# Decoder block on one core: aligned regions, eight row buffers, a tile-by-tile last norm and an earlier start of the gate products

## The chip, the cores and the metric

One core of a Trainium2 chip runs the whole program. The metric is the device time of one execution in microseconds (us); the time before is the median of 3 runs.

## What is computed

The reference is a decoder block on 512 tokens of width 2048: a norm, one wide input projection, two token mixers (spatial gating, gated linear attention), a gated merge, an output projection, and then a channel mixer (PEER) that picks, per token and head, 16 of 16384 experts. Only the last part and the final norm are touched by the change in more than their addresses.

```python
q = (hf @ w_query).reshape(T, PEER_HEADS, 2, PEER_HALF)
s = jnp.einsum('thpd,hpkd->thpk', q, sub_keys)
...                                   # top 16 of 128 + 128 keys, top 16 of their 256 sums
gate = jax.nn.softmax(best, axis=-1)
def block(args):
    u = jnp.take(expert_u, ib, axis=0)
    act = jnp.einsum('td,thkd->thk', hb, u)
    wgt = gb * jax.nn.gelu(act, approximate=False)
    vv = jnp.take(expert_v, ib, axis=0)
    return jnp.einsum('thk,thkd->td', wgt, vv)
...
return rmsnorm(x, g_final)            # x = x + peer(...)
```

## The kernel before

All weights come through one stream of 432 **units** of 1 MB. For each unit SyncE loads `raw` (two slots), ScalarE rounds it to `high` (`high_part`), GpSimd subtracts to get `low` (`low_part`), and TensorE multiplies: every product is made of three float32r matmuls, high by high, high by low and low by high. `high_part` of unit n waits for `unit_done` of unit n-2, `low_part` follows it, and TensorE's unit n waits for that `low_part`. GpSimd's queue is in order, so what stands between two `low_part`s on it delays TensorE when it takes too long.

The PEER part treats the tokens in two ways. Tiles 0 to 2 (384 tokens, `DENSE_T = 3`) are computed **densely** against all 16384 experts: 128 units of activations (the experts' stage, 48 matmuls of 384 columns per unit, `column`), then 128 units of the value product (36 matmuls of 512 columns per unit: 4 experts' groups by 3 tiles by 3, in groups of 12 for one tile). Tile 3 (128 tokens, 128 slots each) is done **sparsely**: `fetch` gathers one row of `expert_u` (later `expert_v`) per token with an indirect DMA on GpSimd's queue into one of 4 buffers `fetched`, and VectorE takes a dot product with it (`dot`), or adds it with a weight (`weighted`). `rows_used` counts the buffers given back; the fetch of slot s waits for slot s-4. `dots_by(unit)` and `sums_by(unit)` say how many slots are to be done by a unit, and both GpSimd and VectorE follow them: GpSimd fetches up to `dots_by(n) + 3` behind `low_part` n, VectorE takes the dots below `dots_by(n + 2)` in its iteration n.

For the dense tiles the gates of the picked experts have to be spread over all 16384: 48 **gate steps**. VectorE makes three one-hot tensors for 8 tokens (`gate_rows`: hit1, rows, hit2), TensorE multiplies them in 16 short matmuls (L1812), ScalarE copies the result out and stores it. `gate_rows` waits on `step_mm` for the gate step before it. The first `LEAD = 24` units of the experts' stage have no gate step; behind them TensorE transposes the slots, ScalarE copies them (`slots_kept`), VectorE makes the list of rows (`slot_i`, `listed_done`), and from there on each second unit is followed by a gate step. VectorE's loop runs `for n in range(LEAD, ETILES, 2)`, and each of its iterations begins with `gate_rows`.

At the end VectorE adds each finished 128x512 block of the value product to `xa` (L1498). ScalarE squares and sums, takes a root (`last_root`), and `final_norm` on VectorE inverts it and scales the whole tile by the inverse and `gfin` (L1524, 128x2048); ScalarE issues the stores. The order on both engines is: everything of tile 3, then the squares of tiles 0 to 2, then one norm after the other.

Addresses are given by hand. SBUF's first free byte in this program is 2145. `region_x` (x_high, x_low), then `raw`, `high`, `low`, `xa`, `xb`, a small region with the identity, and `region_c` follow one another; `region_c` holds, in the value product, the stationary operands `a_high` and `a_low`, and in the gate steps the one-hot tensors. All offsets within the regions that matmuls use are multiples of 512 bytes.

Of the kernel before, what the change touches and what calls it, by code (L numbers as in the profile page):

```python
# [30 lines left out]
P = 128  # L31
T = 512
D = 2048
# [26 lines left out]
ROW_BUFS = 4  # L60

# [3 lines left out]
LEAD = 24  # L65
TRAIL = ETILES - LEAD - 2 * STEPS * STAGES
# [73 lines left out]
def program(nc, x, weights, g_mix, g_ffn, g_final, w_s_t, b_s, ln_g, ln_b, w_up, b_alpha, norm_g,  # L140
            keys_t, g_ffn_row, expert_u, expert_v, out):
    with ExitStack() as ctx:
        place = [nc.sbuf_base + 31 & ~31]
# [22 lines left out]
        small = room(2.15625)  # L166
# [3 lines left out]
        class Region:  # L170
# [33 lines left out]
        bn = c("bn", [P, TT, NB, 6])  # L204
        mean_var = c("mean_var", [P, TT, 2])
# [14 lines left out]
        sgu_sum = c("sgu_sum", [P, T])  # L220

# [69 lines left out]
            region_x + 24 * 1024, region_x + 56 * 1024, region_c + 24 * 1024, region_c + 32 * 1024))]  # L291
# [6 lines left out]
        gfin = at("gfin", [P, D], F32, region_x + 32 * 1024)  # L298

# [85 lines left out]
        rows_in = [sem(f"rows_in{b}") for b in range(ROW_BUFS)]  # L385
# [13 lines left out]
        sparse_done = sem("sparse_done")  # L399

# [26 lines left out]
        def _(pool):  # L427
# [50 lines left out]
            fetches = Count()  # L478

            def fetch(table, slot):  # L480

                n = fetches.next()
                if n > ROW_BUFS:
                    pool.wait_ge(rows_used, n - ROW_BUFS)
                b = (n - 1) % ROW_BUFS
                nc.gpsimd.indirect_dma_start(  # L486
                    fetched[b][:], None, table,
                    bass.IndirectOffsetOnAxis(slot_i[:, slot:slot + 1], 0)).then_inc(rows_in[b], 16)

            fetched_u, fetched_v = 0, 0  # L490
            for n in range(ETILES):
                low_part((n + 1) % 2)
                if n == LEAD:
                    pool.wait_ge(listed_done, 1)
                if n >= LEAD:
                    while fetched_u < SLOTS and fetched_u < dots_by(n) + ROW_BUFS - 1:
                        fetch(expert_u, fetched_u)
                        fetched_u += 1
            assert fetched_u == SLOTS
            for n in range(ETILES):  # L500
                low_part((n + 1) % 2)
                while fetched_v < SLOTS and fetched_v < sums_by(n) + ROW_BUFS - 1:
                    fetch(expert_v, fetched_v)
# [4 lines left out]
        def _(act):  # L508
# [414 lines left out]
            ins.then_inc(slots_kept, 1)  # L923

# [15 lines left out]
            def stage_units(s, half, used=True, before=True):  # L940

                index = s * (2 * STEPS) + LEAD
# [33 lines left out]
            for n in range(TRAIL):  # L976
                if n < PIECES // 2:
                    keep_stage(STAGES - 1, 1, 2 * n)
                    keep_stage(STAGES - 1, 1, 2 * n + 1)
                if n == 3:  # L980
# [3 lines left out]
                if n == 4:  # L984
                    load_pair(1, 1)
                if n == 6:
# [17 lines left out]
            for j in range(2):  # L1004
                act.wait_ge(act_stored[j], stored[j].now())
# [909 lines left out]
```

## Time and profile before

| | us |
|---|---|
| median of 3 runs (4363.61 to 4365.28) | 4364.68 |
| the profiled execution, its own time | 4362.68 |
| its span, first to last instruction | 4360.9 |
| TensorE busy | 4299.3 (99%) |
| GpSimd busy | 2410.7 (55%) |
| VectorE busy | 1972.6 (45%) |
| ScalarE busy | 1284.4 (29%) |
| experts' stage, first unit to first unit of the value product | 2083 to 3248 |
| value product | 3248 to 4336 |

The busy shares are of the span. The mean granted TensorE clock is 0.997 of full speed. A time "at 2297.51" is counted in us from the first instruction.

### The profile page before, as it was taken

How to read it: one execution, taken by the hardware profiler on the slowest of the kernel's cores; microseconds unless marked ns; L12 is line 12 of the kernel's file. 1: busy time of each engine (PE TensorE's matmuls, PEld its weight loads, DVE VectorE, ACT ScalarE, POOL GpSimd, SP SyncE). 2: the span in 40 equal slices, each digit the busy share in tenths (PEclk: the TensorE clock that was granted, in tenths of full speed). 3: DMA queues.
4: the chain of work that ended last, by engine and by line, in shares of the span. 5: the costliest groups of instructions: out<-in, count | busy, mean ns of one | idle time of the engine just before them, and what ended most of it. 6: DMA issues, size and time to landing. Idle time of an engine off the chain costs nothing.

```text
span 4360.9 us, 52577 instructions
## 1 busy us (share of the span) xinstructions
PE 4299.3 (99%) x20777; PEld 3701.7 (85%) x20777; DVE 1972.6 (45%) x2359; ACT 1284.4 (29%) x1108; POOL 2410.7 (55%) x705
## 2 busy tenths in 40 slices
PE   8999999999999999999999999999999999999997
PEld 7888888777787888888999999999997777777776
DVE  2010045111112022058917777777736666666663
ACT  4322222233233122232343333333332222222222
POOL 3444433333343444433557777777767777777773
PEclk9999999999999999999999999999999999999998
DMA  4233322222223333222447888888887877778773
GB/s 164 96 120 120 120 101 87 87 87 77 87 87 143 120 111 118 96 87 87 143 144 277 314 309 310 304 315 304 310 305 285 312 309 309 306 304 317 304 293 115
DMA packets 201730, 859.55 MB, mean 197 GB/s; under 512 B 16784, under 2 KB 98768, under 8 KB 111312
## 3 DMA queue, kind: packets, MB, share of 16 engines
q1 hardware_dynamic: 62928, 458.26, 29.0%
q0 software_dynamic: 36864, 268.45, 15.7%
q10 hardware_dynamic: 101888, 132.23, 8.5%
q8 instruction: 25, 0.41, 0.0%
q14 instruction: 25, 0.20, 0.0%
HBM read 795.96 MB, written 62.91 MB: 197 GB/s over the span
## 4 chain that ended last, share of the span: by engine, by line
PE 95%; POOL 2%; DVE 1%; ACT 1%; issue 1%; DMA 0%; ACTq 0%; SPq 0%; DVEq 0%; POOLq 0%
PE bank L1552 17%; PE bank L1554 17%; PE bank L1553 17%; PE bank L1576 16%; PE bank L1836 7%; PE bank L1840 7%; PE bank L1838 7%; POOL low L455 2%; PE bank L1812 2%; DVE wide L1455 1%; PE wide L1729 0%; PE wide L1721 0%; POOL fetched L486 0%; PE wide L1596 0%; PE wide L1786 0%
## 5 line engine op out<-in xcount | busy, mean ns | idle before, releaser
L455 POOL TENSOR_TENSOR low<-raw,high 128x2048 fp32r<-128x2048 f32 x432 | 2044.0, 4732 | 1815.7 <-ACT high L526 1815.2
L526 ACT ACTIVATE high<-raw 128x2048 fp32r<-128x2048 f32 x432 | 828.0, 1917 | 2564.6 <-PE bank L1554 1436.9
L1552 PE MATMUL bank<-x_high,high 128*128 128x384 f32 (+1 forms) x3808 | 1377.9, 362 | 6.6 <-POOL low L455 6.6
L1554 PE MATMUL bank<-x_high,low 128*128 128x384 f32 (+1 forms) x3808 | 1370.6, 360 | 0.0
L1553 PE MATMUL bank<-x_low,high 128*128 128x384 f32 (+1 forms) x3808 | 1370.0, 360 | 0.0
L1552 PEld LDWEIGHTS bank<-x_high,high 128*128 128x128 f32 x3808 | 715.6, 188 | 76.8 <-issue 8.2
L1554 PEld LDWEIGHTS bank<-x_high,low 128*128 128x128 f32 x3808 | 715.3, 188 | 69.0
L1553 PEld LDWEIGHTS bank<-x_low,high 128*128 128x128 f32 x3808 | 715.5, 188 | 68.1
L1836 PE MATMUL bank<-high,a_high 128*128 128x512 f32 x1536 | 607.5, 395 | 8.5 <-POOL low L455 8.5
L1840 PE MATMUL bank<-high,a_low 128*128 128x512 f32 x1536 | 608.7, 396 | 0.0
L1838 PE MATMUL bank<-low,a_high 128*128 128x512 f32 x1536 | 605.4, 394 | 0.0
L1498 DVE TENSOR_TENSOR xa<-bank,xa 128x512 f32<-128x512 f32 x384 | 263.1, 689 | 402.7 <-PE bank L1840 400.1
L1576 PE MATMUL bank<-high,x_high 128*128 128x512 f32 x1024 | 402.4, 393 | 0.7 <-ACT alow_t L602 0.7
L1576 PE MATMUL bank<-low,x_high 128*128 128x512 f32 x1024 | 400.8, 391 | 0.0
L1576 PE MATMUL bank<-high,x_low 128*128 128x512 f32 x1024 | 400.4, 391 | 0.0
L1836 PEld LDWEIGHTS bank<-high,a_high 128*128 128x128 f32 x1536 | 288.3, 188 | 82.7 <-issue 8.9
L1443 DVE SCALAR_TENSOR_TENSOR fetched<-fetched,wide 128x2048 f32<-128x2048 f32 x128 | 289.5, 2280 | 134.4 <-DMA fetched<-expert_u,slot_i 134.4
L1838 PEld LDWEIGHTS bank<-low,a_high 128*128 128x128 f32 x1536 | 288.3, 188 | 71.2
L1840 PEld LDWEIGHTS bank<-high,a_low 128*128 128x128 f32 x1536 | 288.3, 188 | 69.6
L1455 DVE SCALAR_TENSOR_TENSOR wide<-fetched,slot_w,wide 128x2048 f32<-128x2048 f32 x127 | 298.1, 2347 | 1.5
L1431 DVE TENSOR_TENSOR rows<-hit,gate_t 128x1024 f32<-128x1024 f32 x48 | 256.5, 5343 | 1.7
L1576 PEld LDWEIGHTS bank<-high,x_high 128*128 128x128 f32 x1024 | 192.2, 188 | 46.7 <-issue 5.9
(196 smaller groups left out, 2716.2 us busy)
## 6 DMA issues: line engine op xcount, KB each, us to landing
raw<-weights SPq DMA_DIRECT2D x433, 1024.0 KB, 4.8
act_dram<-act_out ACTq DMA_DIRECT2D x128, 192.0 KB
retrieved_dram<-stage ACTq DMA_DIRECT2D x48, 512.0 KB
act_in<-act_dram ACTq DMA_DIRECT2D x32, 768.0 KB
gates_in<-retrieved_dram ACTq DMA_DIRECT2D x32, 768.0 KB
gates_dram<-sgu_act ACTq DMA_DIRECT2D x32, 256.0 KB, 2.1
gate_in<-gates_dram ACTq DMA_DIRECT2D x32, 256.0 KB, 2.6
xa<-x SPq DMA_DIRECT2D x4, 1024.0 KB, 8.2
```

The lines of the kernel that those rows point to most:

```text
L455: nc.gpsimd.tensor_tensor(low[:, slot, :], raw[:, slot, :], high[:, slot, :].bitcast(F32), ALU.subtract).then_inc(low_done, 1)
L526: nc.scalar.activation(high[:, slot, :], raw[:, slot, :], ACT.Copy).then_inc(high_done, 1)
L1443: nc.vector.scalar_tensor_tensor(out=where[:], in0=where[:], scalar=1.0, in1=wide[:], op0=ALU.mult, op1=ALU.mult, accum_out=slot_act[:, sl ...
L1455: nc.vector.scalar_tensor_tensor(out=wide[:], in0=where[:], scalar=w, in1=wide[:], op0=ALU.mult, op1=ALU.add).then_inc(rows_used, 1)
L1498: nc.vector.tensor_tensor(where, bank[b][:], where, ALU.add).then_inc(evac[b], 1)
L1552: nc.tensor.matmul(o, high[:, slot, w], x_high[:, 0:tiles, k, :], start=(k == 0), stop=False)
L1553: nc.tensor.matmul(o, high[:, slot, w], x_low[:, 0:tiles, k, :], start=False, stop=False)
L1554: ins = nc.tensor.matmul(o, low[:, slot, w], x_high[:, 0:tiles, k, :], start=False, stop=(k == KT - 1))
L1576: ins = nc.tensor.matmul(bank[t][:], left[:, t, k, :], right[:, slot, w], start=first, stop=last)
L1836: nc.tensor.matmul(bank[b][:], a_high[g][:, e, a_t], high[:, slot, w], start=(e == 0), stop=False)
L1838: nc.tensor.matmul(bank[b][:], a_high[g][:, e, a_t], low[:, slot, w], start=False, stop=False)
L1840: ins = nc.tensor.matmul(bank[b][:], a_low[g][:, e, a_t], high[:, slot, w], start=False, stop=(e == EG - 1))
```

## The change

Five things are changed together.

1. **Addresses.** The first region begins at a multiple of 512 and the small region shrinks (two small tensors, `bn` and `mean_var`, move into `region_c`). `region_x` with all that follows moves from 2176 (128 above a multiple of 512) to 2560 (a multiple of 512). `region_c` moves from 184608 (32 above a multiple of 64 and of 256) to 184576 (a multiple of 256).
2. **Row buffers.** Fetches of `expert_v` use 8 buffers, not 4, and run 4 slots ahead of `sums_by`; at most 2 fetches of either table are issued per unit. The fetches of `expert_u` keep 4 buffers.
3. **Start of the gate products.** `LEAD` is 16, and two further plain units (`TURN = 2`) stand on TensorE between the transposes of the slots and the first gate step. The first fetch stands behind `low_part` 17, with one fetch per unit at first. `dots_by` and VectorE's loop begin at `LEAD`, 16.
4. **Begin of the value product.** ScalarE's wait for its last stores stands behind the next `high_part`s, ahead of the second `product_high`.
5. **End.** The last norm is done tile by tile as each tile's last block comes in: ScalarE sums, takes the root and scales the left half, VectorE the right half. The squares go to `junk` instead of `xb`, and the left half is multiplied by `gfin` two units earlier.

```diff
+VALUE_BUFS = 8
...
-LEAD = 24
-TRAIL = ETILES - LEAD - 2 * STEPS * STAGES
+LEAD = 16
+TURN = 2
+TRAIL = ETILES - LEAD - TURN - 2 * STEPS * STAGES
...
-        place = [nc.sbuf_base + 31 & ~31]
+        place = [nc.sbuf_base + 511 & ~511]
...
-        small = room(2.15625)
+        small = room(1.75)
...
         fetched = [at(f"fetched{n}", [P, D], F32, where) for n, where in enumerate((
-            region_x + 24 * 1024, region_x + 56 * 1024, region_c + 24 * 1024, region_c + 32 * 1024))]
+            region_x + 24 * 1024, region_x + 56 * 1024, region_c + 24 * 1024, region_c + 32 * 1024,
+            region_x, region_x + 8 * 1024, region_x + 16 * 1024, region_x + 40 * 1024))]
...
+            def fetch_u(slot):
+
+                if slot >= ROW_BUFS:
+                    pool.wait_ge(rows_used, slot - ROW_BUFS + 1)
+                fetch_row(expert_u, slot, slot % ROW_BUFS)
...
-                if n == LEAD:
+                if n == LEAD + 1:
                     pool.wait_ge(listed_done, 1)
-                if n >= LEAD:
-                    while fetched_u < SLOTS and fetched_u < dots_by(n) + ROW_BUFS - 1:
-                        fetch(expert_u, fetched_u)
+                if n > LEAD:
+                    wanted = min(SLOTS, dots_by(n) + ROW_BUFS - 1, fetched_u + (1 if n < LEAD + 4 else 2))
+                    while fetched_u < wanted:
+                        fetch_u(fetched_u)
                         fetched_u += 1
...
-                while fetched_v < SLOTS and fetched_v < sums_by(n) + ROW_BUFS - 1:
-                    fetch(expert_v, fetched_v)
+                wanted = min(SLOTS, sums_by(n) + VALUE_BUFS // 2, fetched_v + 2)
+                while fetched_v < wanted:
+                    fetch_v(fetched_v)
                     fetched_v += 1
...
-            for j in range(2):
-                act.wait_ge(act_stored[j], stored[j].now())
             act.wait_ge(al_done, lows.next())
             load_pair(2, 0)
             n_groups = ETILES // EG
             high_part()
             act.wait_ge(rows_used, SLOTS)
             nc.scalar.activation(slot_act[:], slot_act[:], ACT.Gelu).then_inc(slot_act_done, 1)
+            for j in range(2):
+                act.wait_ge(act_stored[j], stored[j].now())
             product_high(1)
...
                     if db == NB - 1:
                         act.wait_ge(evac[b], n)
-                        square_sum(t, 1, D - BW, D)
-                        if t > 0:
-                            last_root(t, t - 1)
-            last_root(DENSE_T, DENSE_T - 1)
-            for t in range(DENSE_T):
-                act.wait_ge(normed, 2 * TT * NB + t + 2)
-                act.dma_start(out[t * P:(t + 1) * P, :], xb[:, t, :]).then_inc(out_done, 16)
+                        last_squares(t, 1, D - BW, D)
+                        last_root(t + 1, t)
+                        scale_first(t + 1, t)
+                        store(t + 1, t)
...
+            def last_scale(n, t):
+
+                dve.wait_ge(root_done, 2 * TT + n + 1)
+                nc.vector.reciprocal(norm_inv[:, t:t + 1], norm_root[:, t:t + 1]).then_inc(inv_done, 1)
+                dve.wait_ge(inv_done, n + 1)
+                nc.vector.scalar_tensor_tensor(out=xb[:, t, D // 2:D], in0=xa[:, t, D // 2:D],
+                                               scalar=norm_inv[:, t:t + 1], in1=gfin[:, D // 2:D], op0=ALU.mult,
+                                               op1=ALU.mult).then_inc(normed, 1)
...
+            for n in range(TURN):
+                column(n % 2, tiles=DENSE_T)
             made, outs = Count(), Count()
```

On GpSimd, before, where the first rows of `expert_u` are fetched (`low` is a unit's `low_part`, `fetched0` to `fetched3` the row buffers; 25 `low_part`s of the stage, 0 to 24, stand ahead):

```order
L455 TENSOR_TENSOR low_53<-raw_51,high_52 128x2048 [waits high_done] x25
L486 DMA fetched0_137<-expert_u,slot_i_105 128x2048 [waits listed_done]
L486 DMA fetched1_138<-expert_u,slot_i_105 128x2048
L486 DMA fetched2_139<-expert_u,slot_i_105 128x2048
L455 TENSOR_TENSOR low_53<-raw_51,high_52 128x2048 [waits high_done]
```

The same place now:

```order
L461 TENSOR_TENSOR low_53<-raw_51,high_52 128x2048 [waits high_done] x18
L486 DMA fetched0_137<-expert_u,slot_i_105 128x2048 [waits listed_done]
L461 TENSOR_TENSOR low_53<-raw_51,high_52 128x2048 [waits high_done]
L486 DMA fetched1_138<-expert_u,slot_i_105 128x2048
L461 TENSOR_TENSOR low_53<-raw_51,high_52 128x2048 [waits high_done]
```

The three fetches that stood in a row are now spread over three units.

On GpSimd now, behind `low_part` 26 and `low_part` 27 (slots 13, 14 and 15 of `expert_u`):

```order
L461 TENSOR_TENSOR low_53<-raw_51,high_52 128x2048 [waits high_done]
L486 DMA fetched1_138<-expert_u,slot_i_105 128x2048 [waits rows_used]
L461 TENSOR_TENSOR low_53<-raw_51,high_52 128x2048 [waits high_done]
L486 DMA fetched2_139<-expert_u,slot_i_105 128x2048 [waits rows_used]
L486 DMA fetched3_140<-expert_u,slot_i_105 128x2048 [waits rows_used]
L461 TENSOR_TENSOR low_53<-raw_51,high_52 128x2048 [waits high_done]
```

On VectorE now, its iteration n = 26, which holds the dot of slot 11, the last user of `fetched3` ahead of that fetch:

```order
L1466 TENSOR_TENSOR hit1_132<-iota_57,idx1_t_129 128x1024 [waits step_mm]
L1467 TENSOR_TENSOR rows_133<-hit1_132,gate_t_131 128x1024 [waits dve_step]
L1468 TENSOR_TENSOR hit2_134<-iota_57,idx2_t_130 128x1024
L1484 SCALAR_TENSOR_TENSOR fetched3_140,slot_act_107<-fetched3_140,wide 128x2048 [waits rows_in3]
L1484 SCALAR_TENSOR_TENSOR fetched0_137,slot_act_107<-fetched0_137,wide 128x2048 [waits rows_in0]
```

The `step_mm` of the first of these rows counts the gate steps. Iteration 26 is the sixth, so it waits for the fifth gate step, which TensorE now does behind unit 26; before, iteration n waited for the gate step behind unit n-2.

On ScalarE now, at the end, for tiles 1 and 2 (before, the two sums stood first, then the roots, and the three stores came last):

```order
L1047 ACTIVATE junk1_154,squares_63<-xa_54 128x512 [waits evac2]
L1054 ACTIVATE norm_root_66<-squares_63,norm_ms_65 128x1 [waits sq_done,ms_done]
L1060 ACTIVATE xb_55<-xb_55,norm_inv_67 128x1024 [waits inv_done]
L1067 DMA out<-xb_55 128x2048 [waits scaled,normed]
L1047 ACTIVATE junk2_155,squares_63<-xa_54 128x512 [waits evac3]
L1054 ACTIVATE norm_root_66<-squares_63,norm_ms_65 128x1 [waits sq_done,ms_done]
L1060 ACTIVATE xb_55<-xb_55,norm_inv_67 128x1024 [waits inv_done]
L1067 DMA out<-xb_55 128x2048 [waits scaled,normed]
```

## Rows read from the trace of the kernel before

**Rows 1.** The page's first line, and its chain by engine:

```profile
span 4360.9 us, 52577 instructions
...
PE 95%; POOL 2%; DVE 1%; ACT 1%; issue 1%; DMA 0%; ACTq 0%; SPq 0%; DVEq 0%; POOLq 0%
```

**Rows 2.** Waits of TensorE: who for whom, us in total, times, longest:

```profile
PE bank L1836 <- POOL low L455: 8.5, 14, 1.5
PE bank L1552 <- POOL low L455: 6.6, 5, 4.6
```

**Rows 3.** Chain and timeline of TensorE: start, us, what:

```profile
38.99 174.39 PE bank L1576 x768
...
3399.75 0.40 PE L1836 MATMUL bank<-high,a_high 128*128 128x512 f32 x1
...
3401.85 0.40 PE L1836 MATMUL bank<-high,a_high 128*128 128x512 f32 x1
```

**Rows 4.** Where the gate steps begin: timelines, a window's clock, the chain:

```profile
2291.07 2.30 DVE L1415 TENSOR_TENSOR wide<-xb,gffn_all 128x2048 f32<-128x2048 f32 x1 [96.08 <-ACT gate_t L922]
2295.10 1.22 DVE L1431 TENSOR_TENSOR rows<-hit,gate_t 128x1024 f32<-128x1024 f32 x1
2297.51 2.05 PE L1812 MATMUL bank<-rows,hit 128*128 128x128 f32 x16 [1.50 <-DVE hit L1432]
2299.53 4.54 POOL L455 TENSOR_TENSOR low<-raw,high 128x2048 fp32r<-128x2048 f32 x1
2304.20 0.44 PE L1552 MATMUL bank<-x_high,high 128*128 128x384 f32 x1 [4.64 <-POOL low L455]
2304.20:2308.20 4.00, 4.00 (x14) 4.00 (x15) 3.78 (x3) 0.00 (x0) 3.95 (x2) 0.57 0.94 382
2322.70 1.78 PE bank L1812 x16
2341.15 1.78 PE bank L1812 x16
```

**Rows 5.** Timelines of VectorE, then GpSimd, around unit 59:

```profile
2619.77 1.23 DVE L1430 TENSOR_TENSOR hit<-iota,idx_t 128x1024 f32<-128x1024 f32 x1 [1.36 <-PE bank L1812]
2621.03 5.52 DVE L1431 TENSOR_TENSOR rows<-hit,gate_t 128x1024 f32<-128x1024 f32 x1
2627.61 2.27 DVE L1443 SCALAR_TENSOR_TENSOR fetched<-fetched,wide 128x2048 f32<-128x2048 f32 x1
2634.14 2.29 DVE L1443 SCALAR_TENSOR_TENSOR fetched<-fetched,wide 128x2048 f32<-128x2048 f32 x1 [4.25 <-DMA fetched<-expert_u,slot_i]
...
2619.98 5.50 POOL L455 TENSOR_TENSOR low<-raw,high 128x2048 fp32r<-128x2048 f32 x1 [2.51 <-ACT high L526]
2627.69 0.94 POOL L486 DMA_INDIRECT fetched<-expert_u,slot_i  x1 [0.31 <-issue]
```

**Rows 6.** The chain in the value product, one stretch of eight units:

```profile
3359.83 2.36 DVE wide L1455
3362.45 0.94 POOL fetched L486
...
3427.86 2.36 DVE wide L1455
```

**Rows 7.** Timeline of ScalarE where the value product begins:

```profile
3259.80 1.92 ACT L526 ACTIVATE high<-raw 128x2048 fp32r<-128x2048 f32 x1 [9.23 <-issue]
```

**Rows 8.** Timelines of VectorE and ScalarE at the end:

```profile
4335.67 0.69 DVE L1498 TENSOR_TENSOR xa<-bank,xa 128x512 f32<-128x512 f32 x1 [2.10 <-PE bank L1840]
...
4344.27 0.61 ACT L556 ACTIVATE xb<-xa 128x512 f32<-128x512 f32 x1
4344.80 0.18 ACT L556 ACTIVATION_READ_ACCUMULATOR xb<-xa 128x1 f32 x1
...
4348.56 0.20 ACT L1029 ACTIVATE norm_root<-norm_ms 128x1 f32<-128x1 f32 x1 [2.26 <-DVE norm_ms L1520]
...
4352.07 2.35 DVE L1524 SCALAR_TENSOR_TENSOR xb<-xa,norm_inv,gfin 128x2048 f32<-128x2048 f32 x1
```

More of the change, by code:

```diff
@@ L298, in program @@
         gfin = at("gfin", [P, D], F32, region_x + 32 * 1024)
+        junk = [at(f"junk{t}", [P, D], F32, region_x + (t * 8 if t < DENSE_T else 48) * 1024) for t in range(TT)]
         bank = [ctx.enter_context(nc.psum_tensor(f"bank{b}", [P, BW], F32)) for b in range(4)]
@@ L384, in program @@
         listed_done = sem("listed_done")
-        rows_in = [sem(f"rows_in{b}") for b in range(ROW_BUFS)]
+        rows_in = [sem(f"rows_in{b}") for b in range(VALUE_BUFS)]
         rows_used = sem("rows_used")
@@ L475, in _, with fetch_row @@
                 low_part(0)
[L478 to L485, printed above, removed]
+            def fetch_row(table, slot, b):
                 nc.gpsimd.indirect_dma_start(
@@ L488, in fetch, with fetch_v @@
                     bass.IndirectOffsetOnAxis(slot_i[:, slot:slot + 1], 0)).then_inc(rows_in[b], 16)
+            def fetch_u(slot):
+                if slot >= ROW_BUFS:
+                    pool.wait_ge(rows_used, slot - ROW_BUFS + 1)
+                fetch_row(expert_u, slot, slot % ROW_BUFS)
+            def fetch_v(slot):
+                b = slot % VALUE_BUFS
+                if slot >= VALUE_BUFS:
+                    pool.wait_ge(rows_used, SLOTS + slot - VALUE_BUFS + 1)
+                elif b < ROW_BUFS:
+                    pool.wait_ge(rows_used, SLOTS - ROW_BUFS + b + 1)
+                else:
+                    pool.wait_ge(unit_done, AT["values"]["unit"])
+                fetch_row(expert_v, slot, b)
             fetched_u, fetched_v = 0, 0
@@ L923, in _ @@
             ins.then_inc(slots_kept, 1)
+            pairs(TURN // 2, LEAD)
             kept_stages = [Count(), Count()]
@@ L940, in stage_units @@
             def stage_units(s, half, used=True, before=True):
-                index = s * (2 * STEPS) + LEAD
+                index = s * (2 * STEPS) + (LEAD + TURN)
                 for q in range(STEPS):
@@ L1485, in _, with first_sum, gained @@
             sums = 0
+            def first_sum(n, t):
+                dve.wait_ge(sq_done, 3 * TT + (1 if n == 0 else 2 + n))
+                nc.vector.tensor_scalar(norm_ms[:, t:t + 1], squares[:, 0, t:t + 1], 1.0 / D, EPS, ALU.mult,
+                                        ALU.add).then_inc(ms_done, 1)
+            def gained(t):
+                nc.vector.tensor_tensor(xb[:, t, 0:D // 2], xa[:, t, 0:D // 2], gfin[:, 0:D // 2], ALU.mult)
+            def last_scale(n, t):
[5 more added lines that the diff above has]
+                                               op1=ALU.mult).then_inc(normed, 1)
             product(0)
```

82 lines of the change are left out of this document (49 added, 33 removed).

## The prediction, written before the changed kernel ran

> **What bounds the kernel.** I read the page first, then TensorE's waits, then the chain and the timelines at the places the change touches. TensorE is on 95% of the chain [rows 1] and its waits come to a few us each [rows 2]. So only four things can be won: the rare gaps, the stretch behind the last matmul, the two units' worth of trouble where the gate steps begin, and the pace of the matmuls themselves. Everything else hides under TensorE as long as `low_part` n ends before unit n-1 does. That is the margin to watch: GpSimd is the last link before TensorE in every gap that the rows show.
>
> **Start of the gate steps.** Before, GpSimd waits for `listed_done` and then issues three fetches before its next `low_part`, which ends at 2304.1, and TensorE has sat idle for 4.64 us after an idle of 1.50 at the first gate step. When it restarts, the granted clock of 2304.2 to 2308.2 is 0.57, between the levels of 1.2 and 2.4 GHz [rows 4]. Two gate steps normally lie 18.45 us apart (2322.70 to 2341.15); the first two lie 25.19 apart, so 6.7 are lost between them, and 1.5 ahead of the first: 8.2 us. Now the list is ready while unit 16 runs, only one fetch follows it, and the first gate step is two units later; the three gate tensors alone take 3 by 1.22 [rows 4]. The loss goes: **-8.2**. The transposes need the slots to be ready at unit 16; VectorE had finished them 96 us before it went on at 2291 [rows 4]; the new place is 8 units of 8.3 us, 67 us, ahead of the old one, so some 25 us remain.
>
> **Begin of the value product.** ScalarE waits 9.23 us for its last stores ahead of a `high_part` [rows 7]; TensorE's longest wait on `low` in the value product, 1.5 us, is that one [rows 2]. Moved behind the `high_part`s, the store has landed by the time it is asked for: **-1.5**. If it had not, only `product_high(1)` would be late, which is wanted four units later.
>
> **Gaps in the value product.** Every eighth unit two fetches fall behind one `low_part`; the second waits for a buffer until VectorE's `weighted` ends (3359.83 plus 2.36, then the fetch at 3362.45), `low_part` is late, and TensorE with it. Nine matmuls start over 2.10 us (3399.75 to 3401.85), so a unit of 36 takes 8.40 and eight take 67.2; the stretch from 3359.83 to 3427.86 is 68.03 [rows 3, 6]. That is 0.83 per gap, and of the 14 waits one is the begin: 13 by 0.83, **-10.8**. With 8 buffers slot s waits for slot s-8, which is always done.
>
> **The matmuls' pace.** In most of the program 768 matmuls of 512 columns take 174.39 us, 0.2271 each; in the value product nine take 2.10, 0.2333 each [rows 3]. Both have the same moving operands, `high` and `low`, and the same pattern of three. What differs is the stationary operand: x_high lies 128 above a multiple of 512, a_high 32 above a multiple of 64. Nothing else in the instruction differs. I take it that the new address gives the value product the common pace: 4608 by 0.0062, **-28.9**. That the common pace itself falls, since everything now begins at a multiple of 256 or 512, no row shows; 0.2271 is 14 ns above 512 columns at 2.4 GHz, and a gain of up to that much for each of some 19,000 float32r matmuls is the far end. I take nothing for it, since the nearest rows (128 off, no penalty seen against anything) say nothing of a gain.
>
> The Trainium skill, "SBUF — State Buffer", section Specifications (TRN2), states 16-byte lines for SBUF. Both the old and the new addresses are multiples of 16, so by that rule this term would be 0 and the sum 29 us higher.
>
> **End.** From the last block's add (4335.67) to the end of the span are 25.2 us [rows 1, 8]. The new chain of one tile is add 0.7, sum of squares 0.61 + 0.18, root 0.2, inverse 0.2, and half of the 2.35 us scaling, 1.2 (ScalarE's half lies beside it): 3.1 [rows 8]. Blocks come 12 matmuls or 2.7 us apart, and VectorE adds the next only after scaling the last, so the three chains stand in a row: from 5.4 before the last block to 3 by 3.1 - 5.4 = 3.9 behind it. The store then needs what it needed, 6.5 us from the end of the last scaling (4354.42) to the end of the span. 10.4 for 25.2: **-14.8**. Bounds: 13 if each tile's handing over costs half a us more, 15.6 if the tiles overlap. The half products with `gfin` two units ahead fall where VectorE has only three adds per unit.
>
> **The fetches of `expert_u`: a cost.** Here the change moves TensorE's gate steps by two units against the rest (`TURN`), but neither `dots_by` nor GpSimd's plan nor the 4 buffers. Before, iteration n of VectorE's loop waited for the gate step behind unit n-2; now for the one behind unit n. Rows of before show the lead that is lost: the iteration runs its gate tensors at 2619.77, takes a dot at 2627.61, and then has to wait 4.25 us for the row, fetched too late for it (issued at 2627.69) [rows 5]. VectorE was early and GpSimd never blocked. Two units later it is the other way round. Behind `low_part` n GpSimd fetches up to slot dots_by(n) + 2, for which the dot of slot dots_by(n) - 2 must be done. dots_by rises by 128/108 per unit, by two where it rounds so. Where it rises by two at an odd n, that dot is the first of iteration n-1, which only begins when unit n does. These n are 27, 33, 43, 49, 65, 81, 87, 97 and 103, nine of them (119 is behind the last gate step). Counted from the start of unit n: VectorE's start 0.3, three gate tensors 3.6 (GpSimd stands still, so they take 1.22 each as at 2295.10 and not 5.5), dot 2.3, fetch 0.31 + 0.94, `low_part` 4.5: 12.0 [rows 4, 5]. Unit n ends after 8.4 (half of 18.45 less 1.78, and a little behind a gate step), so TensorE stands for 3.6 us. At even n where it rises by two (38, 54, 60, 70, 76, 92, 108) it is the second dot of an iteration that began with unit n-1: 8.1 + 4.6 + 1.25 + 4.6 = 18.5 against 8.4 + 10.1, on the edge, up to 0.5 each. 9 by 3.6 + 7 by 0.5: **+35.9**. What is queued behind the waiting fetch is the `low_part` itself, which is why TensorE pays in full. A stall of 3.6 may or may not bring the clock down as the 4.64 did; if it does, 4 us at 0.57 are 1.7 lost each, 15 in all. I leave it out and keep it for the range.
>
> **Sum.** Against the profiled execution's own 4362.7: -8.2 - 1.5 - 10.8 - 28.9 - 14.8 = -64.2, and +35.9: 4334.4. It was 2.0 below the median of the three runs, so the forecast is **4336 us**.
>
> **Rivals.**
> - *The pace stays* at 0.2333, the address being no cause but, say, the strided blocks of a_high. For: no row has the same operand at another address. Against: size, type and moving operand are the same in both. 4336 + 29 = 4365, no change. The rule on 16-byte lines would have it so.
> - *No stall from the fetches*: VectorE's first dot gets ahead because TensorE's own start is later than I count. Against: the waits on `step_mm` are fixed by the program. 4336 - 36 = 4300.
> - *Slower: the stall is longer.* Same place, the fetch of the second slot behind `low_part` n. If the gate tensors take their usual 7.9 us [rows 5] and the clock falls (1.7), a stall costs 3.6 + 4.3 + 1.7 = 9.6 and nine cost 86: 4336 - 32 + 86 = 4390. It decides from about 7 us per stall on, where it eats the 64 won. Against it: the gate tensors are long because a `low_part` runs beside them, and here GpSimd waits.
> - *The clock falls after each stall*, the rest as forecast: 4351.
> - *All matmuls gain from the addresses*, 5 ns of the 14 each: 19,000 by 5 is 95 us, about 4240.
>
> **How the numbers follow.** Chances: forecast 0.42 (its own range 4322 to 4350), pace stays 0.17, no stall 0.13, all matmuls gain 0.11, longer stall 0.10, clock falls 0.07. The range from 4292 to 4374 holds all but the last two's far ends: it leaves out the general gain and the longer stall, 0.2. About 0.2%, 8.7 us, is what a measurement of this kernel tells from no change: faster (below 4356) 0.71, within it 0.18, slower 0.11.
>
> **What the changed profile would show.** No wait of TensorE at the first gate step. Nine waits of 3 to 4 us on `low` in the experts' stage, at about units 28, 34, 44, 50, 66, 82, 88, 98, 104, each behind a fetch that waited for VectorE's dot. 36 matmuls of the value product in 8.2 us and no gap on every eighth unit. About 10 us from the last add to the end, the three stores 3 us apart. Wrong it is if units 28 to 104 follow one another without gaps, if the value product stays at 8.4 per unit, or if L1576's 0.227 has moved.

## The result and the profile after

The changed kernel takes **4354.53 us**, the median of seven runs (4346.68 to 4356.41), against 4364.68 for the kernel before, the median of seven (4363.19 to 4368.14). The ratio is 0.9973 [0.9961, 0.9984]: 10 us faster, just beyond what can be told from no change. The forecast was 28.7 us faster. The profiled execution took 4356.41.

TensorE's waits of the changed kernel (who for whom, us in total, times, longest), which answer to [rows 2]:

```profile
PE bank L1605 <- POOL low L461: 33.4, 14, 3.5
...
PE wide L1649 <- DVE x_low L1135: 4.5, 3, 2.7
```

The waits on `low` in the value product are gone, and so is the wait of 1.5 at the first gate step. In their place the experts' stage has 33.4 us of waits on `low`, where it had 6.6. The page of the profile, its first line and GpSimd's group of fetches (count, busy us and mean ns, idle before and what ended it):

```profile
span 4354.7 us, 52540 instructions
...
L486 POOL DMA_INDIRECT fetched<-expert_u,slot_i x128 | 125.9, 984 | 262.3 <-DVE fetched L1484 247.6
```

GpSimd now stands idle for 247.6 us in all until a dot of VectorE ends. The first long stop, in the timelines of VectorE, GpSimd and TensorE at units 27 and 28 (start, us, what, and in brackets the idle time ahead and what ended it):

```profile
2322.83 1.23 DVE L1466 TENSOR_TENSOR hit<-iota,idx_t 128x1024 f32<-128x1024 f32 x1 [6.09 <-PE bank L1867]
2324.09 1.22 DVE L1467 TENSOR_TENSOR rows<-hit,gate_t 128x1024 f32<-128x1024 f32 x1
2325.23 1.22 DVE L1468 TENSOR_TENSOR hit<-iota,idx_t 128x1024 f32<-128x1024 f32 x1
2326.37 2.28 DVE L1484 SCALAR_TENSOR_TENSOR fetched<-fetched,wide 128x2048 f32<-128x2048 f32 x1
...
2328.92 0.94 POOL L486 DMA_INDIRECT fetched<-expert_u,slot_i  x1 [7.40 <-DVE fetched L1484]
2329.87 4.58 POOL L461 TENSOR_TENSOR low<-raw,high 128x2048 fp32r<-128x2048 f32 x1
...
2322.55 0.42 PE L1605 MATMUL bank<-x_high,high 128*128 128x384 f32 x1
...
2334.58 0.68 PE L1605 MATMUL bank<-x_high,high 128*128 128x384 f32 x1 [3.46 <-POOL low L461]
```

Unit 27 begins at 2322.55, the gate tensors 0.28 later at their undisturbed 1.22 each, the dot ends, the fetch goes out, and `low_part` ends 11.9 us behind the start of the unit (12.0 in the forecast). TensorE stands for 3.46. The same picture comes at units 28, 34, 44, 50, 66, 82, 88, 98 and 104. At 39, 55, 61, 71, 77, 93 and 109 the first matmul starts 0.15 to 0.5 later than behind other gate steps, 1.5 in all. These are the units computed; behind unit 13 there is no wait at any other.

What comes behind each long stop is in TensorE's timeline and in the windows (stretch, its length, busy time of PE, PEld, DVE, ACT and POOL, granted clock, DMA share, GB/s):

```profile
2338.58 0.52 PE L1605 MATMUL bank<-x_high,high 128*128 128x384 f32 x1
2338.90 0.52 PE L1606 MATMUL bank<-x_low,high 128*128 128x384 f32 x1
...
2344.10 0.33 PE L1605 MATMUL bank<-x_high,high 128*128 128x384 f32 x1
2344.27 0.33 PE L1606 MATMUL bank<-x_low,high 128*128 128x384 f32 x1
```

```profile
2334.58:2345.50 10.92, 10.92 (x48) 10.92 (x49) 0.00 (x0) 0.00 (x0) 6.48 (x3) 0.74 0.89 344
...
2338.50:2340.50 2.00, 2.00 (x8) 2.00 (x8) 0.00 (x0) 0.00 (x0) 1.84 (x2) 0.54 1.01 426
2342.00:2347.00 5.00, 5.00 (x36) 5.00 (x35) 0.00 (x0) 1.14 (x1) 0.00 (x0) 1.00 0.95 387
```

A matmul of 384 columns starts every 0.32 us until 2340.2, near the lower of the two levels (0.54), and every 0.173 later. The unit's 48 matmuls take 10.9 us instead of 8.25. The nine units behind the long stops take 10.91, 10.79, 10.98, 10.86, 9.82, 10.69, 10.69, 10.92 and 10.84 from first to last matmul start: 22.2 us more than nine undisturbed ones. Here the rest of the gain went. Unit 66 loses 1.6 us and the eight others 2.4 to 2.7.

The end, in the timelines of VectorE, GpSimd and ScalarE (before: [rows 8]):

```profile
4327.92 7.90 DVE L1536 TENSOR_TENSOR xb<-xa,gfin 128x1024 f32<-128x1024 f32 x3
4335.74 2.47 DVE L1558 TENSOR_TENSOR xa<-bank,xa 128x512 f32<-128x512 f32 x4
...
4327.92 5.68 POOL L461 TENSOR_TENSOR low<-raw,high 128x2048 fp32r<-128x2048 f32 x1 [3.55 <-ACT high L545]
...
4336.45 1.49 ACT L1047 ACTIVATE junk<-xa 128x1536 f32<-128x1536 f32 x1 [7.57 <-DVE xa L1558]
...
4340.87 0.62 ACT L1047 ACTIVATE junk<-xa 128x512 f32<-128x512 f32 x1
...
4343.52 0.35 ACTq L1067 DMA_DIRECT2D out<-xb  x1
...
4350.03 0.34 ACTq L1067 DMA_DIRECT2D out<-xb  x1
```

The three stores (4343.52, 4346.77, 4350.03) are 3.25 us apart, as forecast (3.1), but the row of chains starts late: the three half products with `gfin` take 7.90 us beside the last `low_part`, the adds pile up behind them, and ScalarE's three long sums of squares begin only at 4336.45. TensorE's last block is ready at about 4342.5, 12.2 us before the end of the span; before, it was 25.2.

Two of the three kinds of matmul of 512 columns in the value product, in the same 200 us (3400 to 3600) of the kernel before, and then of the changed one (count, busy us, mean ns, idle before):

```profile
L1840 PE MATMUL bank<-high,a_low 128*128 128x512 f32 x282 | 112.3, 398 | 0.0
L1836 PE MATMUL bank<-high,a_high 128*128 128x512 f32 x283 | 111.6, 394 | 1.7 <-POOL low L455 1.7
```

```profile
L1895 PE MATMUL bank<-high,a_low 128*128 128x512 f32 x295 | 114.8, 389 | 0.0
L1891 PE MATMUL bank<-high,a_high 128*128 128x512 f32 x294 | 114.4, 389 | 0.0
```

There are 294 or 295 of each kind instead of 282 or 283, one matmul per 0.2267 us. The whole value product, first to last matmul start, takes 1044.6 us instead of 1087.2. The products of 512 columns that do not read `region_c` (L1576 before, L1629 now) start every 0.227 us in both kernels: their pace has not moved.

### The profile page after: what moved, and what is told of

Its sections match the earlier page's. It is cut to its first block, busy times and chain, and to the rows that moved or that the text cites. A ratio compares the mean times of both kernels' runs of the same rounds, so it can differ in the third digit from the quotient of the medians.

```text
span 4354.7 us, 52540 instructions
## 1 busy us (share of the span) xinstructions
PE 4287.5 (98%) x20777; PEld 3723.3 (86%) x20777; DVE 1923.5 (44%) x2359; ACT 1279.2 (29%) x1104; POOL 2365.8 (54%) x705
## 4 chain that ended last, share of the span: by engine, by line
PE 95%; DVE 2%; POOL 2%; ACT 1%; DMA 0%; issue 0%; SPq 0%; ACTq 0%; DVEq 0%; POOLq 0%
PE bank L1605 17%; PE bank L1606 17%; PE bank L1607 17%; PE bank L1629 16%; PE bank L1893 8%; PE bank L1891 8%; PE bank L1895 8%; PE bank L1867 2%; POOL low L461 1%; DVE fetched L1484 1%; PE wide L1782 0%; PE wide L1774 0%; PE wide L1649 0%; DVE rows L1467 0%; PE wide L1839 0%; PE wide L1770 0%
## 5 line engine op out<-in xcount | busy, mean ns | idle before, releaser
L1605 PE MATMUL bank<-x_high,high 128*128 128x384 f32 (+1 forms) x3808 | 1387.1, 364 | 33.4 <-POOL low L461 33.4
L1891 PE MATMUL bank<-high,a_high 128*128 128x512 f32 x1536 | 597.6, 389 | 0.0
L1895 PE MATMUL bank<-high,a_low 128*128 128x512 f32 x1536 | 597.6, 389 | 0.0
L1629 PE MATMUL bank<-high,x_high 128*128 128x512 f32 x1024 | 402.5, 393 | 0.7 <-ACT alow_t L621 0.7
L1629 PE MATMUL bank<-low,x_high 128*128 128x512 f32 x1024 | 400.5, 391 | 0.0
L1629 PE MATMUL bank<-high,x_low 128*128 128x512 f32 x1024 | 400.2, 391 | 0.0
L486 POOL DMA_INDIRECT fetched<-expert_u,slot_i x128 | 125.9, 984 | 262.3 <-DVE fetched L1484 247.6
L1629 PEld LDWEIGHTS bank<-high,x_high 128*128 128x128 f32 x1024 | 192.2, 188 | 46.4 <-issue 5.9
```

Of the source, the lines that this page charges most:

```text
L1605: nc.tensor.matmul(o, high[:, slot, w], x_high[:, 0:tiles, k, :], start=(k == 0), stop=False)
L1629: ins = nc.tensor.matmul(bank[t][:], left[:, t, k, :], right[:, slot, w], start=first, stop=last)
L1891: nc.tensor.matmul(bank[b][:], a_high[g][:, e, a_t], high[:, slot, w], start=(e == 0), stop=False)
L1895: ins = nc.tensor.matmul(bank[b][:], a_low[g][:, e, a_t], high[:, slot, w], start=False, stop=(e == EG - 1))
```

## Experiments

All times are medians against the kernel before, timed on the same chip, with a 95% interval where there are several rounds. The first two series change the changed kernel.

**Where the stalls come from and what they cost.** `plan` moves GpSimd's plan with TensorE's:

```diff
-wanted = min(SLOTS, dots_by(n) + ROW_BUFS - 1, fetched_u + (1 if n < LEAD + 4 else 2))
+wanted = min(SLOTS, dots_by(n - TURN) + ROW_BUFS - 1, fetched_u + (1 if n < LEAD + 4 else 2))
```

> The changed kernel with one edit: GpSimd fetches the rows of expert_u up to dots_by(n - TURN) + 3 behind low_part n, not dots_by(n) + 3; VectorE's loop and TensorE's order stay. Theory (the fetch of a slot blocks GpSimd's queue until a dot that stands behind a gate step two units later, and TensorE pays with an idle stretch and with a lower clock behind it): the nine waits of 3.5 us and the seven of up to 0.5 at units 28 to 109 are gone, and with them the slow restarts (units 28, 34, 44 and so on last 8.2 us and not 10.8). The experts' stage shrinks by about 55 us, the whole to about 4299. Rival (the slow restarts are there for another reason, such as the early gate steps or the addresses): the waits go, units still lose clock, and the whole is about 4320. Second rival (VectorE now waits for rows that come late, and gate steps are late): waits of TensorE at L1867.

Measured: 4299.39 us, ratio 0.9852 [0.9836, 0.9867], 55.1 below the changed kernel. No unit of the experts' stage behind unit 13 waits. TensorE's waits on `low`, and GpSimd's timeline where the second fetch of the pair (slot 15) stands now:

```profile
PE bank L1605 <- POOL low L461: 2.0, 4, 0.9
```

```profile
2338.20 0.94 POOL L486 DMA_INDIRECT fetched<-expert_u,slot_i  x1 [0.30 <-DVE fetched L1484]
```

The pair now stands two `low_part`s later and the dot is done: a wait of 0.30, not 7.40. The 55.1 are accounted for by 31.1 of long waits, 1.5 of short ones and 22.2 of slow restarts, 54.8 together. In the two traces the experts' stage differs by 57.5 (1212.5 and 1155.0 from first to last matmul start). Of the 2.7 left over, 1.5 lie at the stops themselves: between the last matmul start before a stop and the first behind it are 3.80 us instead of 0.17, so that each costs 3.63 and not 3.46.

Two kernels shorten the wait and keep the rest. They leave out gate tensors: `stall_mid` makes `hit1` only for the first token group, `stall_short` neither `hit1` nor `rows` behind it, so the dense experts' gates aren't those of the reference.

```diff
-                then(nc.vector.tensor_tensor(hit1[:], keys, by_key(idx1_t, token), ALU.is_equal))
+                if token == 0:
+                    then(nc.vector.tensor_tensor(hit1[:], keys, by_key(idx1_t, token), ALU.is_equal))
```

> The changed kernel in which VectorE leaves out hit1 in all but the first of the 48 gate steps, so that the gates of the dense experts are wrong: 1.2 us less between a gate step and the first dot behind it. Theory (the stall of TensorE is the chain gate tensors, dot, fetch, low_part): the nine waits go from 3.5 to about 2.3 us, the seven small ones vanish. If the clock hangs on the length of the stretch, the units behind last some 8.3 to 9.5 us and the whole takes about 4299 + 9 by 2.3 + 0 to 11 = 4320 to 4331; if any stall costs the full 2.5, 4342.

> As stall_mid, but rows are left out too (the gates of the dense experts are wrong): the nine waits about 1.1 us. If the clock hangs on the length of the stretch: the units behind last 8.3 us, the whole 4299 + 10 = 4309. If any stall costs the full 2.5: 4331.

Measured: `stall_mid` 4325.15, 0.9911 [0.9895, 0.9928]; `stall_short` 4312.36, 0.9878 [0.9862, 0.9895]. TensorE at unit 28 and the window behind it, first of the one, then of the other:

```profile
2330.55 0.44 PE L1606 MATMUL bank<-x_high,high 128*128 128x384 f32 x1 [2.23 <-POOL low L461]
```

```profile
2330.55:2334.50 3.95, 3.95 (x14) 3.95 (x15) 0.00 (x0) 0.10 (x1) 3.91 (x2) 0.57 0.71 223
```

```profile
2331.68 0.44 PE L1606 MATMUL bank<-x_high,high 128*128 128x384 f32 x1 [1.11 <-POOL low L461]
```

```profile
2331.68:2335.68 4.00, 4.00 (x23) 4.00 (x24) 0.00 (x0) 1.22 (x2) 3.95 (x2) 1.00 0.78 268
```

Each gate tensor taken away shortens the wait by its own 1.1 to 1.2 us, at the same nine units, which shows the chain gate tensors, dot, fetch, `low_part`. And the restart is slow behind nine of nine waits of 3.46, behind three of nine of 2.23 (units 28, 44 and 98, 9.83 us each instead of 8.26), and behind none of nine of 1.11. So the lowered clock belongs to the stop, not to these units. From `plan`, 9 by 2.23 and 3 by 1.6 make 4324 for `stall_mid`, which took 4325, and 9 by 1.11 make 4309 for `stall_short`, which took 4312 (4309 to 4313); counted from start to start, as above, they make 4326 and 4311.

**The start of the gate steps.** `lead24` is the changed kernel without part 3 (its edit also gives GpSimd's fetches of `expert_u` and ScalarE's stores of the last gates back their old order), `lead18` keeps the early start but has no `TURN`. The lines that set the start:

```diff
-LEAD = 16
-TURN = 2
+LEAD = 24
+TURN = 0
```

> The changed kernel without its third part: the gate steps begin behind 24 units as before, with the old plan of fetches for expert_u. Theory: this part was worth -8.2 us at its place and cost the stalls, 31 us of waiting and about 22 of lowered clock; without it the changed kernel takes about 4299 + 8 = 4307. Rival (the part was worth nothing even without the stalls): 4299.

```diff
-LEAD = 16
-TURN = 2
+LEAD = 18
+TURN = 0
```

> The changed kernel with LEAD = 18 and TURN = 0: the gate steps still begin behind 18 units, but nothing stands between the transposes of the slots and the first gate step, and dots_by and VectorE's loop begin at 18 with them. Theory (the nine stalls come from the two units by which TensorE's gate steps trail the plan, not from the early start): no wait of TensorE on low behind unit 20, no slow restart; the wait ahead of the first gate step is back and may be longer than 1.5 us, as the first tensors are not ready; about 4302. Rival (the early start itself crowds GpSimd, whatever the plan): stalls of some us stay and the time is above 4320.

Measured: `lead24` 4306.64, 0.9869 [0.9854, 0.9884]; `lead18` 4310.64, 0.9877 [0.9862, 0.9892]. Against `plan`, `lead24` costs 7.3: it has back the wait of 4.6 at unit 25, the 1.5 at the first gate step and 1.6 of slow restart, 7.7 together, close to the forecast 8.2. As it stands, part 3 made the kernel 48 us slower than it is without it (4354.53 to 4306.64). `lead18` has no wait on `low` behind unit 20, as expected, and missed its number by 9. TensorE's waits, and the timelines of VectorE and TensorE, say why:

```profile
PE bank L1866 <- DVE hit L1467: 9.8, 2, 8.0
```

```profile
2246.69 5.51 DVE L1467 TENSOR_TENSOR hit<-iota,idx_t 128x1024 f32<-128x1024 f32 x1
...
2252.26 3.64 PE L1866 MATMUL bank<-rows,hit 128*128 128x128 f32 x16 [7.99 <-DVE hit L1467]
```

The gate tensors start at 2244.29, behind the slot list, and the last takes 5.51 beside a `low_part`; TensorE stands for 7.99 and then does the 16 matmuls in 3.64 instead of 1.95, at a granted clock of 0.54. The second wait, 1.86 at 2292.83, has a slow gate step behind it too (3.50 us, 0.55). `TURN` covers these waits: it is worth 11 us once the fetch plan follows it.

**The pace of the value product's matmuls.** `before_c128` is the kernel before with `bn` and `mean_var` moved and the first base kept, so that only `region_c` moves (to 184192); `before_aligned` takes over all addresses of the change:

```diff
-        small = room(2.15625)
+        small = room(1.75)
```

> The kernel before with bn and mean_var moved into region_c and the small region cut to 1.75 KB, but without the new base: region_c begins 128 above a multiple of 256 (was 32 above), everything ahead of it stays where it was (128 above a multiple of 512). Theory (what costs is a stationary operand that begins off a multiple of 64): the value product's matmuls go from 0.2333 to 0.2267 us, about 28 us less, the gaps on every eighth unit stay and grow to about 1 us each: about 4338. Rival (256 or 512 is needed): no change, 4365. Second rival (it was the strides of a_high, not its address): no change either, and the run before_aligned shows none.

> The kernel before with the change's addresses alone (base at a multiple of 512, region_c at a multiple of 256). Theory (64 is enough): the same as before_c128, about 4338, and L1576's 0.227 us unmoved. Rival (more comes from 256 or 512): below before_c128. It also shows whether the front of the program loses the 1.5 us that the changed kernel lost ahead of the experts' stage: with the addresses as the cause, its first expert unit begins at about 2084.6, otherwise at 2083.1.

Measured: 4341.90, 0.9947 [0.9932, 0.9962], and 4341.82, 0.9946 [0.9931, 0.9961]. The pace is 0.2268 in both, so the strides of `a_high` are out as the cause, and so is the need of a base at a multiple of 512. The gain is 23, not 29, because units now end sooner and GpSimd's two fetches per eighth unit don't: the waits on `low` there grow from 8.5 [rows 2] to

```profile
PE bank L1836 <- POOL low L455: 16.0, 20, 2.7
```

So parts 1 and 2 help each other: without eight buffers the faster pace loses a quarter of its worth.

Then the forecast's reason. `plan_off32` puts every region of `plan` 32 above a multiple of 64:

```diff
-        place = [nc.sbuf_base + 511 & ~511]
+        place = [(nc.sbuf_base + 511 & ~511) - 352]
```

> The kernel of the run plan with its first region 32 above a multiple of 64 (352 lower), and all regions with it. Theory (a stationary operand off a multiple of 64 costs 4, 4 and 11 ns by its place in the group of three): every float32r matmul pays, some 19,000 by 6.2 ns, 119 us: about 4418, L1629 at 0.233. Rival (moving operands pay as well): more than that, 0.24 and above. Rival (the value product was special): only the value product slows, 4328.

Measured: 4298.62, 0.9849 [0.9834, 0.9864], as `plan`, where the theory gave 4418. No matmul is slower, so the offset of an address is not the cause. What `plan_off32` keeps is the distance between the regions. Four kernels change that, by a second term ahead of `region_c`. `rel32_c` has only that term; `rel32_x`, `rel64` and `rel128` also lower the first region, by 352, 64 and 128, and add as much back here, so that `region_c` stays where it was:

```diff
+        place[0] += 32
         region_c = room(0)
```

> The kernel of the run plan with region_c alone 32 higher: first region at a multiple of 512, region_c 32 above a multiple of 64, the same address it had before the change. The run plan_off32 had every region 32 above a multiple of 64 and lost nothing, so an address off 64 by itself is not the cause. Theory (what costs is that the stationary operand and the moving one begin at different places modulo 64): the value product goes back to 0.2333 us per matmul, 8.40 per unit, and the whole to about 4299 + 29 = 4328. Rival (the stationary operand may lie anywhere, the cause was elsewhere in the change): 4299.

> The kernel of the run plan with everything but region_c at 32 above a multiple of 64, region_c at a multiple of 64. Theory (the difference modulo 64 costs, whichever of the two is off): as in rel32_c, 0.2333 in the value product and about 4328; the other products, whose operands are both 32 off, stay at 0.227. Rival (only a stationary operand off 64 beside a moving one on 64 costs): 4299.

> The kernel of the run plan with everything but region_c 64 lower: both at multiples of 64, their difference 64 modulo 128. Theory (64 is the measure): 0.2267 in the value product and 4299. Rival (the measure is 128 or more): a slower pace in the value product.

> The kernel of the run plan with everything but region_c 128 lower: the difference of region_c to the first region is 384 modulo 512, 128 modulo 256. Differences of 160, 288 and 320 were slow, of 256 fast (in three pairs of absolute addresses), and 0 fast in all other products. Theory A (the difference must be a multiple of 128): 0.2267 in the value product, 4299. Theory B (a multiple of 256): 0.2333 and about 4331.

Measured (the last two are single runs; the value product is from first to last matmul start):

| kernel | region_x | region_c | distance, modulo 256 | us per matmul | value product | time |
|---|---|---|---|---|---|---|
| `plan` | 2560 | 184576 | 0 | 0.2267 | 1045.7 | 4299.39 |
| `plan_off32` | 2208 | 184224 | 0 | 0.2267 | 1045.9 | 4298.62 |
| `rel32_c` | 2560 | 184608 | 32 | 0.2333 | 1075.6 | 4329.18 |
| `rel64` | 2496 | 184576 | 64 | 0.2333 | 1075.6 | 4332.42 |
| `rel32_x` | 2208 | 184576 | 96 | 0.2343 | 1080.1 | 4335.84 |
| `rel128` | 2432 | 184576 | 128 | 0.2324 | 1071.1 | 4325.16 |

The matmuls of one kind, as above, of `plan_off32` and then of `rel32_c`:

```profile
L1891 PE MATMUL bank<-high,a_high 128*128 128x512 f32 x295 | 114.8, 389 | 0.0
```

```profile
L1892 PE MATMUL bank<-high,a_high 128*128 128x512 f32 x287 | 113.5, 396 | 0.0
```

`rel32_c` has a ratio of 0.9918 [0.9902, 0.9935], `rel32_x` of 0.9935 [0.9918, 0.9952]. `rel32_c` came at its number; `rel64` refutes the theory that 64 is the measure, and `rel128` that 128 is. `rel32_x` was 8 us over its number, 4.5 of them by a pace that is slower still, and `rel128` 6 below its own: the five slow distances are not equally slow. The kernel before has 160 and 0.2333.

The fast pace in the value product comes at three absolute positions of the pair (`plan`, `plan_off32`, `before_c128`), and all three have the same distance, 182016 bytes, which is 256 above a multiple of 512; each of five other distances modulo 256 is slow. That 0 modulo 512 is fast as well is seen in the products that do not read `region_c`: their operands lie a multiple of 512 apart, and they keep 0.227 us in every run here. Together this gives a multiple of 256; distances of 192 and 224 modulo 256 were not tried. `high` and `low` lie at multiples of 512 from `region_x`, and all regions ahead of `region_c` move as one block. So the distance between the two operands of a matmul is the likeliest reading, but these runs can't tell it from a distance of `region_c` to another region of the block. What in the chip makes it so stays open.

**A better end, and one loop less.** `plan_tail` moves the three half products from in front of unit 126's adds to behind each of them:

```diff
-                    for t in range(DENSE_T):
-                        gained(t)
...
                     nc.vector.tensor_tensor(where, bank[b][:], where, ALU.add).then_inc(evac[b], 1)
+                    if n == ETILES - 2:
+                        gained(t)
```

> The kernel of the run plan, and in it the three half products with gfin for tiles 0 to 2 stand one unit later, each behind its tile's add in unit 126, not all three behind unit 125. In the changed kernel they took 7.9 us for 3.6, beside the last low_part, and the adds of unit 126 and the squares came late. Theory: at the new place GpSimd is idle, each takes 1.2 us in a gap of 2 us, the squares of units 0 to 2 start at once, and the end from the last matmul shrinks from about 12.2 to 10.5 us: 1.5 to 2 us below the run plan. Rival (the chains of the three tiles bound the end anyway): same time as plan.

Measured: 4295.42, 0.9842 [0.9828, 0.9855], 4.0 below `plan`, twice what was expected. In the traces the end, from the start of the last matmul, shrinks from 12.8 to 9.7 us, by 3.1; the spans of the profiled runs differ by 2.3, as the stretch ahead of the experts' stage happened to be 0.7 longer. VectorE's timeline:

```profile
4272.68 4.37 DVE L1536 TENSOR_TENSOR xb<-xa,gfin 128x1024 f32<-128x1024 f32 x1
4276.97 0.68 DVE L1558 TENSOR_TENSOR xa<-bank,xa 128x512 f32<-128x512 f32 x1
4277.57 1.21 DVE L1536 TENSOR_TENSOR xb<-xa,gfin 128x1024 f32<-128x1024 f32 x1
4278.71 0.68 DVE L1558 TENSOR_TENSOR xa<-bank,xa 128x512 f32<-128x512 f32 x1
```

Only the first still falls beside the last `low_part`.

`peel` adds to this one pair of units (6 and 7) written out ahead of ScalarE's loop, so that the loop is entered with the function table that it leaves:

```diff
-            pairs((LEAD - 6) // 2, 6)
+            for j in range(2):
+                expert_unit(j, 6 + j)
+            pairs((LEAD - 8) // 2, 8)
```

> The kernel of the run plan_tail, and the first pair of ScalarE's loop behind the Exp (units 6 and 7) is written out ahead of it, so that the loop holds no loads of activation tables (two of 1.28 us per pass before). Theory (ScalarE's high_part comes 2.6 us late in each even unit from 6 to 14, and the waits of 0.5 to 1.1 us at units 7 to 13 are these): some 2 to 4 us less than plan_tail, about 4292. Rival (those waits come from VectorE's long operations holding back low_part): the same as plan_tail, 4295.

Measured: 4293.11 (4292.48 to 4295.74), 0.9838 [0.9824, 0.9851], the fastest here, 61.4 below the changed kernel. ScalarE's table loads in the lines of `high_part` and of the activations' copy, of `plan_tail` and then of `peel`:

```profile
L545 ACT ACT_TABLE_LOAD x12 | 15.4, 1283 | 90.9 <-PE bank L1629 61.4 <-PE bank L1607 29.5
L904 ACT ACT_TABLE_LOAD x6 | 7.7, 1283 | 0.1
```

```profile
L545 ACT ACT_TABLE_LOAD x7 | 9.0, 1283 | 61.4 <-PE bank L1631 61.4
L904 ACT ACT_TABLE_LOAD x2 | 2.6, 1283 | 0.0
```

There are nine loads fewer, TensorE's waits on `low` in the experts' stage go from 2.0 to 0.7, and the stage is 1.9 us shorter. The medians differ by 2.3, which is of the size of the spread of either kernel's runs (1.9 and 3.3).

## Why the prediction was wrong

The forecast was 4334.4 for the profiled execution, which took 4356.4. By its own terms:

| term | forecast | measured |
|---|---|---|
| gate steps' start | -8.2 | -7.3 (from `lead24` against `plan`) |
| pace, gaps and begin of the value product | -41.2 | -42.6 |
| end | -14.8 | -13.0 |
| nine long stalls | +32.4 (9 by 3.6) | +31.1 (9 by 3.46) |
| seven short ones | +3.5 | +1.5 |
| lowered clock behind the stalls | 0, "I leave it out" | +22.2 |
| ahead of the experts' stage | 0 | +1.5 |

**The step that failed** is the sentence "A stall of 3.6 may or may not bring the clock down as the 4.64 did; ... I leave it out". All nine brought it down, at 2.5 us each and not the 1.7 that I had for the rival: the forecast with 22 added is 4356, the measured time, as the other differences in the table, of 2 us at most, cancel. The one row that spoke to it, the restart at 0.57 [rows 4], was behind a stop of the same order, and no row that I read spoke against it. So 0.07 was far too little for that rival; by the row it was the likelier case. The price was low too. It was right for the stop that it was read from, which cost 1.6 us (unit 25 of the kernel before: 9.84 instead of 8.26), and for unit 66; behind the eight other stops the slow matmuls ran on longer, at unit 28 from 2334.58 to 2340.2, 5.6 us. Why a stop of 3.46 mostly costs more than one of 4.64 stays open.

**The stalls themselves** came as worked out, in place, number and length. That they are the fetch plan's is shown by `plan`; that each is made of gate tensors, dot, fetch and `low_part` by `stall_mid` and `stall_short`. The rivals of no stall and of a longer one are out: the gate tensors took 1.22 us each while GpSimd waited. One reading was wrong, without weight in the sum: GpSimd is not "the last link before TensorE in every gap that the rows show", as the wait of 1.50 in [rows 4] is behind VectorE's `hit`, the same link as in `lead18`.

**The pace** had the right size (0.0062 forecast, 0.0066 measured) for a wrong reason; that it came right was luck. I read "32 above a multiple of 64" off the only pair of addresses that I had; `plan_off32` refutes it, and the four kernels behind it point to the distance between the operands modulo 256. "Nothing else in the instruction differs" passed over this distance: by the addresses of the kernel before it is a multiple of 512 in L1576 and 160 above a multiple of 256 in the value product. The rival that all matmuls gain is out, as L1629 keeps 0.227. The rival that the pace stays is out too. It came with the rule of the Trainium skill, "SBUF — State Buffer", Specifications (TRN2), that SBUF has 16-byte lines. Every address tried is a multiple of 16, and the pace still moves by 3%: in this case the measurement decides against reading that rule as "all addresses at the start of a line are equally good".

**The gaps** are gone as forecast, and the wait at the begin of the value product with them. (In `plan` a wait of 1.03 on `low` stands there again, behind a `high_part` that waited for its load of `raw`.) As to the gaps, `before_c128` shows that they would nearly have doubled without the eight buffers, which the sum of separate terms did not contain.

**The end** fell 1.8 short. Each tile's chain was right (3.25 for 3.1) and the last store took less than reckoned (4.7 for 6.5 us), but the row of chains began late behind the half products and ended 7.5 behind the last block instead of 3.9. My sentence that they "fall where VectorE has only three adds per unit" looked at how much VectorE has to do and not at what runs beside it: `low_part`, beside which the same kind of operation took 5.5 instead of 1.22 already in [rows 5]. The Trainium skill, "SBUF — State Buffer", section "SBUF: two separate sides", says that a GpSimd instruction that reads SBUF and a VectorE operation with two SBUF inputs take turns for whole instructions at a shared pair of ports. The trace agrees: 7.90 for three that take 1.21 each is 4.3 more, most of the 5.68 of the `low_part`.

**Ahead of the experts' stage** TensorE waits 4.5 for `x_low` instead of 2.9. `before_aligned`, whose experts' stage begins at 2084.3, seemed to lay it on the addresses. But of kernels with the same addresses `stall_mid` and `lead18` show 2.9 (2081.8 and 2081.5) and `stall_short` 4.5, and `before_c128`, with the old first address, shows 4.5 too. So neither the addresses nor the other parts of the change decide it, and its cause stays open.

The changed kernel's own runs spread more (4347 to 4356) than those of `plan` (4299.0 to 4300.2). Three or four slow restarts fewer would make such a run, and the mean granted clock of the two shortest (0.994, where the longest has 0.992) fits that; only one was traced, so it is not shown.

## What to carry to other kernels

When one engine's work is moved by k steps against the others, move with it every plan that feeds or drains it: GpSimd's fetch plan was left two units behind, and one `- TURN` is worth 55 us, five times the gain of the whole change. Price a stop of TensorE with its restart: here a stop of 3.5 us costs 6. Before an address is blamed, move both operands together and then one alone. And keep VectorE's elementwise operations of two inputs away from GpSimd's where something waits for them, however idle VectorE is: three of 1.21 us took 7.90 here.

## What the hardware showed unexpectedly

- The value product's float32r matmuls of 512 columns start every 0.2267 us when `region_c`, with the stationary operand, lies 182016 bytes (a multiple of 256) behind `region_x`, and every 0.232 to 0.234 us at distances of 32, 64, 96, 128 and 160 modulo 256.
- Behind a stop of 3.46 us the granted clock was lowered nine times of nine, behind one of 2.23 three times of nine, behind one of 1.11 never. The restart cost 2.5 us on average at 3.46 and 1.6 at 2.23. The length of the stop is not all: behind 4.64 in the kernel before it cost 1.6 as well, and in `lead18` a stop of 1.86 had a granted clock of 0.55 behind it, where the one of 1.50 in the kernel before was followed by a gate step of 2.05 us.
